# Transposing x tiles and attention values by DMA within SBUF instead of on TensorE

## The diff under test

x tiles 6 to 31 and the attention values of all tiles are transposed by DMAs from SBUF to SBUF, issued on SP. The pre-norm gain of those x tiles is applied in the normalisation, with a copy of the gain on all partitions (`gpreb`, 512 KB, loaded at the start). `hT` of these tiles is written by the DMA, so the copy from PSUM falls away; the gate multiply reads the transposed values in SBUF (`ycT`). The waits on PSUM banks B_S0 and B_S1 change with it. The SBUF set aside for descriptors of DMAs that GpSimd issues is given as 8192 bytes. The first six x tiles and the memory tiles are transposed as before. `T_DMA` is 6.

```diff
...
 def build_program():
-    nc = bass.Bass("TRN2", target_bir_lowering=False)
+    nc = bass.Bass("TRN2", target_bir_lowering=False, dynamic_dma_scratch_size=8192)
...
     rdm = ring("rdm", [P, 4], F32, 2)
     ybc = ring("ybc", [P, 512], BF16, 2)
+    ycT = ring("ycT", [P, 4, P], BF16, 2)
     yT = ring("yT", [P, 8, P], BF16, 3)
...
     def xa_tile(n):
         return tO if n == 3 else xa[n % 3]
+    def tr_count(n):
+        return 16 * ((n - T_DMA) // 2 + 1)
...
         for n in range(4, 7):
             load_x(n)
+        q.dma_start(out=gpreb[:], in_=gpreb_d).then_inc(d_gpreb, 16)
         for step in range(-2, NT + 2):
...
             n = step + 1
             if 0 <= n < NT:
+                q.wait_ge(v_pvs, n + 1)
+                q.wait_ge(v_pvm, n + 1)
+                if n >= 2:
+                    q.wait_ge(v_ctr, n - 1)
+                q.dma_start(out=ycT[n % 2][:], in_=ybc[n % 2][:], transpose=True).then_inc(d_ycT[n % 2], 16)
                 if n >= 2:
                     q.wait_ge(d_out[n % 2], 16 * (n // 2))
                 else:
                     q.wait_ge(v_bias, 1)
                 q.dma_start(out=xd[n % 2][:], in_=x_d[n * P:(n + 1) * P, :]).then_inc(d_xd[n % 2], 16)
+            n = step + 8
+            if n < NT:
+                s, t = divmod(n, 4)
+                q.wait_ge(v_xs, seq_x(n) + 1)
+                if s >= 2 and t == 0:
+                    q.wait_ge(p_pj, (s - 1) * GPS)
+                q.dma_start(out=hT[s % 2][:, :, t * P:(t + 1) * P], in_=xs[n % 2][:], transpose=True).then_inc(d_tr[n % 2], 16)
         for i in range(2):
...
             if j == 0:
-                q.wait_ge(v_hT, seq_x(4 * s + 3) + 1)
+                q.wait_ge(v_hT, seq_x(min(4 * s + 3, T_DMA - 1)) + 1)
+                if s:
+                    for i in range(2):
+                        q.wait_ge(d_tr[i], tr_count(4 * s + 2 + i))
             if s == 0 and j in (0, 4, 7, 8, 14, 18):
...
             q.wait_ge(v_vhat, n + 1)
-            q.wait_ge(v_hT, seq_x(min(n + 6, NT - 1)) + 1)
             if n == 0:
+                q.wait_ge(v_hT, seq_x(4) + 1)
                 q.wait_ge(v_wsT, 1)
...
             q.wait_ge(v_E, 2 * n + 2)
             if n:
-                q.wait_ge(v_ctr, n)
+                q.wait_ge(v_pvs, n)
             else:
...
                                  rhs=mvaug[s // 4][:, mb, h, 0:65], start=(mb == 0), stop=(mb == 1))
             r.then_inc(p_pvm, 1)
-
-        def y_transposes(n):
-            q.wait_ge(v_pvs, n + 1)
-            q.wait_ge(v_pvm, n + 1)
-            v = bk[B_S1][:, 0:256].bitcast(BF16).rearrange("p (k c) -> p k c", k=4)
-            for c in range(4):
-                r = q.transpose(out=v[:, c, :], in_=ybc[n % 2][:, c * P:(c + 1) * P], identity=ident_bf[:])
-            r.then_inc(p_ctr, 1)
...
                 if part == 0:
                     mem_logits(s, 0)
-            if has_n:
-                y_transposes(n)
             if has_b:
                 project(s, j + 4)
             if step >= 0:
                 out_project(step, 1)
-            if step + 8 < NT:
-                q.wait_ge(v_hT, seq_x(step + 8))
-                if has_n:
-                    q.wait_ge(v_pvm, n + 1)
-                transposes(seq_x(step + 8), B_S0)
             if has_b and part in (0, 3):
...
             if ja >= 2:
-                q.wait_ge(p_tr, ja - 1)
+                if ja - 2 >= seq_x(T_DMA):
+                    q.wait_ge(d_tr[ja % 2], tr_count(ja - 6))
+                else:
+                    q.wait_ge(p_tr, ja - 1)
                 q.wait_ge(g_ra, ja - 1)
...
                             op0=ALU.mult).then_inc(v_xs, 1)
+        def normalise_x(n):
+            if n == T_DMA:
+                q.wait_ge(d_gpreb, 16)
+            q.wait_ge(g_rr, seq_x(n) + 1)
+            q.scalar_tensor_tensor(out=xs[n % 2][:], in0=xa[n % 3][:], scalar=rrA[n % 2][:, 0:1], in1=gpreb[:],
+                                   op0=ALU.mult, op1=ALU.mult).then_inc(v_xs, 1)
         def hT_out(ja, bank, gam, dst, col):
...
         def hT_x(n, bank):
             s, t = divmod(n, 4)
-            if s >= 2 and t == 0:
-                q.wait_ge(p_pj, (s - 1) * GPS)
             hT_out(seq_x(n), bank, gpre, hT[s % 2], t * P)
...
             q.wait_ge(v_rden, n + 1)
             if n >= 2:
-                q.wait_ge(p_ctr, n - 1)
+                q.wait_ge(d_ycT[n % 2], 16 * (n // 2))
             q.tensor_tensor(out=ybc[i][:, 0:256].rearrange("p (h d) -> p h d", h=4), in0=o[:, :, 0:64],
...
         def y_out(n):
             s, t = divmod(n, 4)
-            q.wait_ge(p_ctr, n + 1)
+            q.wait_ge(d_ycT[n % 2], 16 * (n // 2 + 1))
             q.wait_ge(a_pj, s * GPS + G_Z[7] + 1)
             if n >= 3:
                 q.wait_ge(p_out, 2 * (n - 2))
-            v = bk[B_S1][:, 0:256].bitcast(BF16).rearrange("p (k c) -> p k c", k=4)
-            q.tensor_tensor(out=yT[n % 3][:, 4:8, :], in0=v, in1=sz47[s % 2][:, :, t * P:(t + 1) * P],
+            q.tensor_tensor(out=yT[n % 3][:, 4:8, :], in0=ycT[n % 2][:], in1=sz47[s % 2][:, :, t * P:(t + 1) * P],
                             op=ALU.mult).then_inc(v_ctr, 1)
...
                 out_scale(step, 0)
             if step + 8 < NT:
-                normalise(seq_x(step + 8), xa_tile(step + 8))
+                normalise_x(step + 8)
             if has_b and part == 1:
...
             if step >= 0:
                 out_scale(step, 1)
-            if step + 8 < NT:
-                hT_x(step + 8, B_S0)
             if has_b and part == 2:
...
```

More of the change, by code:

```diff
@@ L26 @@
 G_Z = (18, 19, 20, 21, 14, 15, 16, 17)
+T_DMA = 6
 PIECES = [(512, 1152), (2176, 2688), (2688, 2816), (0, 512), (1664, 2176), (1152, 1664)]
@@ L64, in build_program @@
     gmem_d = din("gmem", [P, 8])
+    gpreb_d = din("gpreb", [P, D])
     gpost_d = din("gpost", [P, D])
@@ L91, in build_program @@
     gmem = sb("gmem", [P, 8])
+    gpreb = sb("gpreb", [P, D])
     gpost = sb("gpost", [P, D])
@@ L147, in build_program @@
     d_x3 = sem("d_x3")
+    d_tr = [sem(f"d_tr{i}") for i in range(2)]
+    d_ycT = [sem(f"d_ycT{i}") for i in range(2)]
+    d_gpreb = sem("d_gpreb")
     d_xd = [sem(f"d_xd{i}") for i in range(2)]
@@ L157, in build_program @@
     p_tr, p_pj, p_mkv, p_lg = sem("p_tr"), sem("p_pj"), sem("p_mkv"), sem("p_lg")
-    p_sp, p_pvs, p_pvm, p_ctr, p_out, p_bias = sem("p_sp"), sem("p_pvs"), sem("p_pvm"), sem("p_ctr"), sem("p_out"), sem("p_bias")
+    p_sp, p_pvs, p_pvm, p_out, p_bias = sem("p_sp"), sem("p_pvs"), sem("p_pvm"), sem("p_out"), sem("p_bias")
     a_sq, a_pj, a_mk, a_lg, a_sq2, a_const = sem("a_sq"), sem("a_pj"), sem("a_mk"), sem("a_lg"), sem("a_sq2"), sem("a_const")
@@ L1000, in _prep_shared @@
     d["gmem"] = f(np.asarray(mem_norm_g)[0].reshape(8, P).T)
+    d["gpreb"] = f(np.broadcast_to(np.asarray(pre_norm_g)[0][None, :], (P, D)))
     d["gpost"] = f(np.broadcast_to(np.asarray(post_norm_g)[0][None, :], (P, D)))
```

## The computation

```python
h = rms_norm(x, pre_norm_g)                          # x: (16, 2048, 1024)
proj = h @ w_in                                      # 1024 -> 2816
a_u, a_v, sq, sk, sv, mq, z = jnp.split(proj, ...)
y_a = chunked_spatial_gating(gelu(a_u), gelu(a_v), v_norm_g, v_norm_b, w_spatial, b_spatial)
y_b = sliding_window_attention(sq, sk, sv, attn_sinks, rel_bias)   # 4 q heads, 2 kv heads x 64
mk, mv = split(rms_norm(mem, mem_norm_g) @ w_mem_kv)
y_c = memory_cross_attention(mq, mk, mv)                           # 4 heads x 64, 256 memory tokens
y = concat([y_a, y_b, y_c]) * silu(z)                # 512 + 256 + 256 columns
x = x + rms_norm(y @ w_out, post_norm_g)
```

## Baseline

| | |
|---|---|
| time, median of 3 | 633.59 us (633.45 to 635.3) |
| profiled execution | 633.93 us, span 632.4 us on the slowest core |
| TensorE matmul busy | 533.3 us (84%) |
| VectorE / ScalarE / GpSimd busy | 369.1 / 338.9 / 166.9 us |
| stretch 280 to 350 us: TensorE busy, granted clock, DMA share | 65.19 of 70 us, 0.98, 0.27 |
| four tiles in steady state | 67.2 us (the same projection matmul of successive groups begins at 153.29, 220.21, 287.39 and 354.98 us) |
| stretch 560 to 632 us (tail): TensorE busy | 48.52 of 72 us |

### Profiler output for the unedited kernel

How to read it: one execution, slowest core, us unless ns; L and a number is a source line. 1 busy time by engine, 2 the same in 40 slices (tenths; PEclk the granted TensorE clock), 3 DMA queues, 4 the chain that set the end, 5 groups by cost and what they waited for, 6 DMA issues and landing times.

```text
span 632.4 us, 12227 instructions; the slowest of 8 cores (628.0 to 632.4 us)
## 1 busy us (share of the span) xinstructions
PE 533.3 (84%) x3428; PEld 262.4 (41%) x3428; DVE 369.1 (58%) x1010; ACT 338.9 (54%) x580; POOL 166.9 (26%) x284
## 2 busy tenths in 40 slices
PE   0646597998999899998999899989998999997564
PEld 0315343453445444453445344534453444543221
DVE  0514515557765767566766586577657664785532
ACT  2323326664665575675657575757665765574110
POOL 5303102223231341232232223232313321333110
PEclk9987869998999999998999899999999999998866
DMA  8999972021222122223222213212322112122221
GB/s 188 219 254 201 196 128 68 34 79 57 95 106 101 68 101 101 101 101 102 100 101 101 85 58 134 100 61 101 102 100 85 52 66 68 67 99 73 75 89 67
DMA packets 25556, 64.58 MB, mean 102 GB/s; under 512 B 3473, under 2 KB 11793, under 8 KB 25490
## 3 DMA queue, kind: packets, MB, share of 16 engines
q1 hardware_dynamic: 16130, 54.88, 25.2%
q0 software_dynamic: 9360, 8.91, 10.2%
HBM read 55.92 MB, written 16.78 MB: 115 GB/s over the span
## 4 chain that ended last, share of the span: by engine, by line
PE 62%; DVE 12%; issue 8%; DMA 7%; ACT 6%; POOL 3%; DVEq 1%; ACTq 0%; POOLq 0%
PE bk L252 26%; PE bk L409 15%; PE bk L259 8%; DMA sb_wmem_bf<-wmem 7%; DVE sb_hT L641 3%; DVE sb_tO L759 2%; PE bk L268 2%; DVE sb_vhat L685 2%; POOL sb_rs L881 2%; PE bk L342 2%; ACT L514 1%; PE bk L354 1%; ACT sb_junk L580 1%; PE bk L239 1%; DVE sb_xs L635 1%
## 5 line engine op out<-in xcount | busy, mean ns | idle before, releaser
L252 PE MATMUL bk<-sb_hT,sb_win_bf 128*128 128x512 bf16 x1088 | 257.5, 381 | 6.4 <-ACT sb_sztmp L525 3.4
L252 PEld LDWEIGHTS bk<-sb_hT,sb_win_bf 128*128 128x128 bf16 x1088 | 99.2, 98 | 110.4 <-issue 12.7
L409 PE MATMUL bk<-sb_wout_bf,sb_yT 128*128 128x512 bf16 x512 | 132.5, 406 | 10.0 <-DVE sb_tO L759 6.8
L759 DVE TENSOR_TENSOR sb_tO<-bk,sb_gpost 128x512 f32<-128x512 f32 x64 | 44.0, 687 | 71.9 <-ACT sb_junk L580 71.7
L409 PEld LDWEIGHTS bk<-sb_wout_bf,sb_yT 128*128 128x128 bf16 x512 | 50.1, 102 | 78.4 <-issue 30.0
L580 ACT ACTIVATE sb_junk<-bk 128x512 bf16<-128x512 f32 x64 | 38.2, 598 | 66.2 <-PE bk L409 66.1
L259 PE MATMUL bk<-sb_win_bf,sb_hT 128*128 128x512 bf16 x256 | 67.8, 413 | 1.2 <-DMA sb_win_bf<-win 1.2
L889 POOL TENSOR_TENSOR sb_yT<-sb_tA,sb_gu 128x512 bf16<-128x512 f32 x32 | 51.2, 1599 | 57.8 <-DVE sb_tA L704 45.3
L490 ACT ACTIVATE sb_xs<-sb_xa 128x1024 bf16<-128x1024 f32 x35 | 37.0, 1056 | 25.5 <-DMA sb_xa<-mem 14.0
L869 POOL TENSOR_SCALAR sb_rrA<-sb_ssA 128x1 f32<-128x1 f32 x36 | 6.9, 192 | 160.4 <-ACT sb_xs L490 158.9
L714 DVE TENSOR_TENSOR sb_E<-sb_E,sb_EBT 128x512 bf16<-128x512 f32 (+1 forms) x64 | 45.8, 756 | 0.2 <-ACT sb_E L558 0.2
(11 more groups left out here) (84 smaller groups left out, 650.5 us busy)
## 6 DMA issues: line engine op xcount, KB each, us to landing
sb_xd<-x SPq DMA_DIRECT2D x32, 512.0 KB, 4.3
out<-sb_xd SPq DMA_DIRECT2D x32, 512.0 KB, 2.6
sb_xa<-x SPq DMA_DIRECT2D x31, 512.0 KB, 5.5
sb_win_bf<-win POOLq DMA_DIRECT2D x4, 1024.0 KB, 55.3
sb_xa<-mem SPq DMA_DIRECT2D x4, 512.0 KB, 14.9
sb_wout_bf<-wout POOLq DMA_DIRECT2D x2, 1024.0 KB, 38.6
sb_win_bf<-win POOLq DMA_DIRECT2D x1, 1280.0 KB, 20.0
sb_wmem_bf<-wmem POOLq DMA_DIRECT2D x1, 1024.0 KB, 46.1
```

The lines of the kernel that those rows point to most:

```text
L252: r = q.matmul(out=o[:], lhsT=win_bf[:, k, col:col + P], rhs=hT[s % 2][:, k, :], start=(k == 0), stop=(k == 7))
L409: r = q.matmul(out=bk[B_D][:], lhsT=yT[n % 3][:, k, :], rhs=wout_bf[:, k, half * 512:(half + 1) * 512], start=(k == 0), stop=(k == 7))
L759: q.tensor_tensor(out=tO[:, hs], in0=bk[B_D][:], in1=gpost[:, hs], op=ALU.mult).then_inc(v_o, 1)
```

## Forecast, written ahead of the run

The prediction took TensorE to bound the steady part. From 634 us it took at most 53 us of transposes and waits and gave back 10 (tail), 14 (groups) and 3 (start): 608, rounded down to 607 us, range 582 to 665.

## Timing with the edit

New time over old: 0.935, so faster.

The changed kernel takes 592.38 us (median of 4, 591.94 to 597.06) against 634.44 us before, a ratio of 0.935 (95% interval 0.9297 to 0.9404), 42 us less. The profiled execution took 591.94 us, with a span of 590.4 us on the slowest core.

What follows compares the result with a forecast made beforehand.

Steps and rivals of the forecast that it cites:

- TensorE bounds the steady part: Between start and tail: TensorE nine tenths busy in nearly every slice, a tile taking 16.8 us.
- The wait of the spatial matmul, 26.4 us: Spatial matmul no longer waits for VectorE's copy of the transposed x tile: 26.4 us of TensorE in 13 places saved.
- Matmul time taken off TensorE, 16.5 us for x and 10.2 us for attention: Steady part: transposes of 26 x tiles at 0.64 us each and attention's of 32 tiles, half as many matmuls each, saved.
- New waits on the x transpose at the start of a group of four tiles, 14 us: Projection groups: last x tile arrives late by DMA after a longer normalisation; 2 us charged at each of seven groups.
- Tail, +10 us: Last four tiles, without projections: waiting for the attention tile's DMA adds about 2.5 us each.
- Start, +3 us for the 512 KB more: DMA-bound start: the extra 512 KB load adds 3 us at 200 GB/s.
- DMA engines as the new bound, about 700 us: Rival, steady tiles: transposes occupying DMA engines 10 us (x) and 5 us (attention) bound a tile at 19.5 us; slower 0.32.

## Looking back

### Why the prediction was right, and where its sum was not

The main cause of the measured 42 us is a dependence that the change removed and that has nothing to do with who transposes. Before, the transposed x tile lay in the PSUM bank that the next step's spatial matmul writes, so TensorE stood still until VectorE had copied the tile out, up to 3 us at a time, and then, behind most of the long holes, ran for about 3 us at a granted clock of 0.50. With all transposes left on TensorE and only the PSUM banks of x tile and attention values exchanged, the kernel took 604.79 us instead of 636.0, 31 us less. With the attention values by DMA and the x tile on TensorE, moving the x tile to the other bank alone took the time from 632.17 to 593.92 us.

Point by point:

- *TensorE bounds the steady part, and the gain is there.* Right: the 20 tiles between the fifth and the twenty-fifth store took 332.4 to 336.6 us before and 296.9 to 302.7 us after.
- *The wait of the spatial matmul, 26.4 us.* The right mechanism, undersized, and it is the largest term. Removed alone, with the attention values by DMA, it was worth 38 us (632.17 to 593.92 us); with all transposes on TensorE the bank exchange gave 31 us and left a wait of 6.0 us. The idle time in the list of waits leaves out what follows it: after the 2.96 us hole at 351.6 us the next three groups of matmuls took 1.6 us more than their usual time. With the hole gone the same 3300 matmuls were busy 517.7 us instead of 529.7. Where the Trainium skill, "TensorE: Matmul & The Clock Gate", section "Why this matters for your kernels", advises against idle gaps between bursts, the trace agrees: holes of 2.69 to 3.05 us lowered the clock five times of seven, holes of 0.7 to 1.3 us did not.
- *Matmul time taken off TensorE, 16.5 us for x and 10.2 us for attention.* Too large, and treated as if it added to the other terms. It priced the eight transposes of a tile from the busy time on the page before, 22.9 us / 36 tiles, which counts the pipelined end of each group. In the stream they delay the next matmul by 0.45 us, not 0.64, as these rows of the kernel with x on TensorE through the other bank show:

```profile
312.60 0.61 PE L246 MATMUL bk<-sb_ident_bf,sb_xs 128*128 128x128 bf16 x8
...
313.05 1.89 PE L259 MATMUL bk<-sb_hT,sb_win_bf 128*128 128x512 bf16 x8
```

  The attention's four delay it by 0.23 us (313.58 to 313.81 us in the kernel with the banks exchanged). That makes 11.7 and 7.4 us, 19.1 in all, an estimate. The Trainium skill, "TensorE: Matmul & The Clock Gate", section "Back-to-back issue gap", gives 56 ns for an isolated matmul of 128 columns at 2.4 GHz and about 81 ns in a real stream of weight loads and matmuls; the trace, with a weight load for each, has 56 ns each, so here the first holds and the second does not.

  How much of this time is gained depends on what else TensorE waits for. Put back into the changed kernel, the x matmuls cost only 1.4 us, because TensorE's wait for the x transpose fell from 7.7 to 3.5 us and the slower matmuls behind it went. The attention part alone gained 3.7 us, because the hole at the spatial matmul, still there, grew from 26.4 to 29.4 us. Leaving out seven of eight x transposes, with the banks exchanged, gained 3.6 us while the waits of TensorE for VectorE rose from 6.0 to 14.1 us. Where no new wait stood behind, the time was gained: from the exchanged banks, moving the attention values to DMA took 604.79 to 593.92 us, and the kernel with only x by DMA took 587.65 us. These are 10.9 and 17.1 us less, and each holds, besides the matmuls, a wait of 6.0 us of the spatial matmul for the gate multiply. So the transposes are worth something once the hole is gone. The 11 us of the 42 that the banks alone do not give come from them and from that last wait, less the new waits for the DMAs.
- *New waits on the x transpose at the start of a group of four tiles, 14 us.* About right. TensorE waits 7.7 us in 4 places, the longest 3.1 us, and with the 4.7 us of slower matmuls behind two of them that is 12.4 us. The estimate of 5 us for the x transpose was near (4.4 us), that of 4 us for the attention's too long (2.5 us).
- *Tail, +10 us.* Wrong, the step that failed outright; it took VectorE's wait for the attention's DMA to lie on the path: 48.0 to 51.4 us before and 47.5 to 51.8 us after, from the 28th of 32 stores to the end. VectorE does wait there for the transposed values, up to 3.7 us, but off the path. Without projections the chain goes through the single bank of the output projection: matmuls, square, scaling, next matmuls. So it reads in the chain of waits of the changed kernel's tail (start us, us, engine and tile; L431 is the output projection, L598 its square on ScalarE, L782 the scaling on VectorE):

```profile
574.13 0.70 ACT sb_junk L598 x2
...
574.92 0.70 DVE sb_tO L782
...
575.76 3.59 PE bk L431 x8
...
579.54 0.70 ACT sb_junk L598 x2
...
580.40 0.70 DVE sb_tO L782
...
581.23 1.90 PE bk L431 x8
```

- *Start, +3 us for the 512 KB more.* Not seen: 134.2 to 138.3 us to the first store before, 134.7 to 140.2 us after, and the median of the eight cores is not later (137.3 and 136.8 us).
- *DMA engines as the new bound, about 700 us.* Did not come: their share of the steady stretches up to 420 us rose from 0.26 to 0.29 before to 0.47 to 0.55, about 3 us more of each tile (an estimate, half of 15.0 us against 0.27 of 16.8) and not 15. The Trainium skill, "VectorE: DVE Perf Modes", section "The three transpose paths", gives 1309 ns for a 128x128 block by DMA; the eight blocks of an x tile would by that take 10.5 us (an estimate), near the 10 us of this rival. Here eight blocks landed in 3.1 to 4.4 us from issue and four in 2.5, so the measurement decides against adding blocks up in this way.

So the sum came out 15 us too high by errors of both signs. The hole was 12 us short (38 instead of 26.4), and 13 us of tail and start and 2 us of the group starts were charged for nothing; against this the matmuls were 8 us too large. Put right, 38 + 19 - 12 gives 45 us, near the measured 42. That the errors partly cancelled, and that the forecast lay inside its range, is in part luck; the direction and the largest term were not.

Why the attention's DMA, which alone gains 3.7 us, costs 4.7 us once x goes by DMA too (587.65 us without it, 592.38 us with it), is shown in part. With it the x transpose lands 4.4 us after issue instead of 3.1, TensorE waits 7.7 us for it instead of 2.5, and 4.7 us of slower matmuls follow where without it there are none: 9.9 us more, against 7.4 us of matmuls saved. Open is what delays the transpose. The 512 KB load of the residual tile, held back by the attention's transpose in the order of the SP queue, goes out just ahead of the x transpose. That this order is the cause is only argued; no run has the other order, with or without the x matmuls put back.

### What to carry to other kernels

Before moving work off a busy engine, look at what its waits are for. Here two uses of one PSUM bank cost more (31 us) than the transposes did (19 us), and a new assignment of banks cost nothing. Price a hole of TensorE, an old one as well as one that the change brings, with the slower matmuls behind it, from the granted clock, and price work taken away by how much later the next instruction starts, and only up to the next dependence. Price one term of a change in more than one surrounding: the same x matmuls were worth 1.4 us where they filled waits and about 11 us where they did not (17.1 less the 6.0 us wait, an estimate between two kernels that also differ in the attention's bank). When a change has two parts, measure each: here the x tiles by DMA alone, at 587.65 us, beat both together.

### What the runs showed of the hardware

- A DMA transpose from SBUF to SBUF of 128x1024 bf16 landed 3.1 us after issue (median of 26) with no other transpose in the step, and 4.4 us with the attention's; 128x512 took 2.5 us. The SP queue was held 1.2 us by the issue of each, against 0.34 us for a plain store of 512 KB.
- In the kernel before, a hole of 2.69 to 3.05 us was followed by a granted clock of 0.50 five times of seven. In the changed kernel one of 2.13 us was too, and one of 2.02 us was not. The length of the hole alone does not say which: the longest in the kernel before, 3.05 us, had no fall of the clock behind it.
- Eight 128x128 transposes, each with its weight load, delayed the next matmul by 0.45 us at a granted clock of 1.00.
- The same 3300 matmuls kept TensorE busy 529.7 us with these holes and 517.7 us without.
